# Gate activations as tanh in small pieces, memory operand beside a projection, half of the recurrence's gating inside its last rounds

## What was changed

- Sigmoid of `f_b`, `g_a`, `g_b` is computed as 0.5 + 0.5 tanh(x/2): tanh on ScalarE in pieces of two tiles (128x512), one fill after they are projected, and the 0.5s folded into the operations that use the result. The two silus go one each behind the second and fourth tile of `br_attn`.
- `fmix` brings `f_b` into its decay two tiles at a time in the fills; `hprep` keeps one operation.
- The memory operand's gain steps stand behind each `br_attn` tile and no longer after all of them.
- `hgate` of head pairs 0 and 1 stands in rounds 5 and 6 of the second group. Pairs 2 and 3 stay at the end. `HLo` and `GL` exchange their slabs.
- The first half (4 of 8 input tiles) of the three side-by-side products of `br_hgrn` is put ahead of `hg_norm` of pairs 2 and 3, as a step `begin`.

```diff
@@ -124,8 +124,8 @@
         decF, decB = slab("decF", 4, [4, T]), slab("decB", 4, [4, T], F32, SLAB // 2)
         qk = [slab("qk0", 5, [2, 4, T]), slab("qk1", 12, [2, 4, T])]
         KX, VX = slab("KX", 13, [DT, T]), slab("VX", 0, [2, D])
-        HH, HLo = slab("HH", 7, [DT, T], F32R), slab("HLo", 8, [DT, T], F32R)
-        GH, GL = slab("GH", 1, [DT, T], F32R), slab("GL", 2, [DT, T], F32R)
+        HH, HLo = slab("HH", 7, [DT, T], F32R), slab("HLo", 2, [DT, T], F32R)
+        GH, GL = slab("GH", 1, [DT, T], F32R), slab("GL", 8, [DT, T], F32R)
         hres = slab("hres", 3, [DT, T])
         NH, NL = slab("NH", 5, [DT, T], F32R), slab("NL", 6, [DT, T], F32R)
         QX = slab("QX", 7, [DT, T])
@@ -485,33 +485,57 @@
         todo += [("i_b", t, ("tok", ib, t, NX), False) for t in range(0, 8, 2)]
         todo += [(n, t, ("R", d, NX), True) for n, d in (("og_b", og), ("g_a", ga), ("g_b", gb)) for t in range(8)]
 
+        n_gates, filled, mixes = [0], [], []
+
+        def gate_piece(a, fn):
+
+            n_gates[0] += 1
+            steps.append(("gates", {"g": n_lin[0] - 1, "a": a, "fn": fn}))
+            return n_gates[0]
+
+        def gate_pieces():
+
+            while mixes:
+                steps.append(("fmix", mixes.pop(0)))
+            while filled:
+                n, a, t = filled.pop(0)
+                count = gate_piece(a[:, t - 1:t + 1, :], "half")
+                if n == "f_b":
+                    mixes.append({"t": t, "gates": count})
+
         def fill_w():
+            gate_pieces()
             for _ in range(3):
                 if todo:
                     n, t, ev, feat = todo.pop(0)
                     lin_step(n, t, DT, feat, XW, T, ev)
-                    if n == "og_b" and t == 7:
-                        steps.append(("gates", {"g": n_lin[0] - 1, "sig": [fb], "silu": [qb, og]}))
+                    if n in ("f_b", "g_a", "g_b") and t % 2:
+                        filled.append((n, ev[1], t))
 
         attention([head_a(h) for h in range(A_HEADS)], fill_w)
         while todo:
             fill_w()
         att_a_groups = len(groups)
-        steps.append(("gates", {"g": n_lin[0] - 1, "sig": [ga, gb], "silu": []}))
+        gate_pieces()
+        ab_gates = n_gates[0]
         steps.append(("hprep", {}))
 
 
         NM = new_norm(D, T)
         br_ops = operand(AH, AL)
+        ops = []
+        x_done = n_split[0]
         for t in range(8):
             lin_step("br_attn", t, DT, True, br_ops, T, ("gate_a", None))
             sq_step(NM, t, memT[:, t, :], after="mem")
+            gain_step(t, memT[:, t, :], "norm_mem", MH[:, t, :], ML[:, t, :], None, x_done)
+            ops.append(n_op[0])
+            if t == 1:
+                q_gates = gate_piece(qb[:, :, :], "silu")
+            elif t == 3:
+                o_gates = gate_piece(og[:, :, :], "silu")
         rt_step(NM)
         g_br_attn = stage_last["br_attn"]
-        ops = []
-        for k in range(DT):
-            gain_step(k, memT[:, k, :], "norm_mem", MH[:, k, :], ML[:, k, :])
-            ops.append(n_op[0])
         MW = operand(MH, ML, ops=ops)
         kv = [("k_x", t, ("R", KX, NM), True) for t in range(8)] + [("v_x", t, ("tok", VX, t, NM), False) for t in range(0, 8, 2)]
         ROUNDS = LEVELS + 2
@@ -526,7 +550,14 @@
             hg_norms.append(N)
             rt_step(N)
 
-        hg_norms = []
+        hg_norms, hg_ops = [], []
+
+        def hg_gate(pr):
+
+            n_op[0] += 1
+            steps.append(("hgate", {"N": hg_norms[pr], "pr": pr}))
+            hg_ops.extend([n_op[0]] * 2)
+
         defer[0] = True
         hform(0)
         for i in range(2 * ROUNDS):
@@ -545,21 +576,22 @@
                 hg_norm(i - ROUNDS)
             if i in (ROUNDS + 4, ROUNDS + 5):
                 bc_step(hg_norms[i - ROUNDS - 4])
+            if i in (ROUNDS + 5, ROUNDS + 6):
+                hg_gate(i - ROUNDS - 5)
         evac_pending()
         defer[0] = False
         steps.append(("load_again", {}))
         steps.append(("ahead", {}))
+        begun_br = len(steps)
         hg_norm(2)
         hg_norm(3)
-        ops = []
-        for pr, N in enumerate(hg_norms):
-            n_op[0] += 1
-            steps.append(("hgate", {"N": N, "pr": pr}))
-            ops += [n_op[0]] * 2
-            if pr < 2:
-                bc_step(hg_norms[pr + 2])
-        feat8("br_hgrn", operand(HH, HLo, ops=ops), ("gate_b", None))
+        bc_step(hg_norms[2])
+        bc_step(hg_norms[3])
+        hg_gate(2)
+        hg_gate(3)
+        feat8("br_hgrn", operand(HH, HLo, ops=hg_ops), ("gate_b", None))
         together("br_hgrn", range(3))
+        steps.insert(begun_br, ("begin", next(s for kind, s in steps if kind == "lin" and s["stage"] == "br_hgrn")))
 
         def residual(stage, op, kts, gain, H, L, beside=None, ada_each=0):
 
@@ -1054,7 +1086,7 @@
             def linear(s):
                 if "members" in s:
                     if s is s["members"][0]:
-                        side_by_side(s["members"])
+                        side_by_side(s["members"], range(DT // 2, DT) if s["g"] in begun else range(DT))
                 else:
                     products(s, range(DT // 2, DT) if s["g"] in begun else None)
                 if "bc" in s:
@@ -1063,7 +1095,10 @@
             def begin(s):
 
                 begun.append(s["g"])
-                products(s, range(DT // 2))
+                if "members" in s:
+                    side_by_side(s["members"], range(DT // 2))
+                else:
+                    products(s, range(DT // 2))
 
             def products(s, ks):
                 g = s["g"]
@@ -1148,7 +1183,7 @@
                         return X[:, :, k, :] if wide else X[:, 0, k, :]
                     return X[:, k, :]
 
-                for k in range(DT):
+                for k in ks:
                     if op["ops"] is not None:
                         pe.wait_ge(op_ready, op["ops"][k])
                     if "gates" in first:
@@ -1460,10 +1495,10 @@
             def gates_(s):
 
                 after_lin(act, s["g"])
-                for a in s["silu"]:
-                    scal.activation(a[:, :, :], a[:, :, :], ACT.Silu).then_inc(gates_ready, 1)
-                for a in s["sig"]:
-                    scal.activation(a[:, :, :], a[:, :, :], ACT.Sigmoid).then_inc(gates_ready, 1)
+                if s["fn"] == "silu":
+                    scal.activation(s["a"], s["a"], ACT.Silu).then_inc(gates_ready, 1)
+                else:
+                    scal.activation(s["a"], s["a"], ACT.Tanh, scale=0.5).then_inc(gates_ready, 1)
 
             def gain(s):
 
@@ -1602,7 +1637,8 @@
                 chain(vec.tensor_add(lbt[:, 0, :], lbt[:, 1, :], lbt[:, 2, :]))
                 chain(vec.reciprocal(lbt[:, 0, :], lbt[:, 0, :]))
                 chain(vec.tensor_mul(lbt[:, 0, :], lbt[:, 0, :], lbt[:, 1, :]))
-                chain(vec.tensor_scalar(lbt[:, 3, :], lbt[:, 0, :], -1.0, 1.0, ALU.mult, ALU.add))
+                chain(vec.tensor_scalar(lbt[:, 3, :], lbt[:, 0, :], -0.5, 0.5, ALU.mult, ALU.add))
+                chain(vec.tensor_scalar(lbt[:, 1, :], lbt[:, 0, :], 0.5, 0.5, ALU.mult, ALU.add))
                 chain(vec.tensor_sub(lamt[:, 4:5], lamt[:, 3:4], lamt[:, 2:3]))
                 vec.tensor_scalar(lamt[:, 4:5], lamt[:, 4:5], -LAM_INIT, None, ALU.add).then_inc(tables, 1)
 
@@ -1647,12 +1683,14 @@
                     chain(vec.tensor_mul(r, r, O_[:, t, 0:W]))
                     two_parts(H[:, t, :], L[:, t, :], r).then_inc(gate_used, 1)
                 elif ev[0] == "gate_a":
-                    dve.wait_ge(gates_ready, 5)
-                    vec.tensor_mul(ga[:, t, :], ga[:, t, :], bank[:, 0:W]).then_inc(free, 1)
+                    dve.wait_ge(gates_ready, ab_gates)
+                    vec.scalar_tensor_tensor(ga[:, t, :], ga[:, t, :], 1.0, bank[:, 0:W], ALU.add, ALU.mult).then_inc(free, 1)
                 elif ev[0] == "gate_b":
-                    chain(vec.tensor_mul(gb[:, t, :], gb[:, t, :], bank[:, 0:W]))
+                    chain(vec.scalar_tensor_tensor(gb[:, t, :], gb[:, t, :], 1.0, bank[:, 0:W], ALU.add, ALU.mult))
                     chain(vec.tensor_add(gb[:, t, :], gb[:, t, :], ga[:, t, :]))
-                    two_parts(GH[:, t, :], GL[:, t, :], gb[:, t, :]).then_inc(free, 1)
+                    chain(vec.tensor_scalar(GH[:, t, :], gb[:, t, :], 0.5, None, ALU.mult))
+                    vec.scalar_tensor_tensor(GL[:, t, :], gb[:, t, :], 0.5, GH[:, t, :].bitcast(F32),
+                                             ALU.mult, ALU.subtract).then_inc(free, 1)
                 elif ev[0] == "add":
                     dve.wait_ge(x_again, 16)
                     vec.tensor_add(ev[1][:, t, :], ev[1][:, t, :], bank[:, 0:W]).then_inc(free, 1)
@@ -1771,13 +1809,15 @@
 
                 pr = s["pr"]
                 r = r_of(s["N"], 512)
-                dve.wait_ge(hg_out, 4)
+                dve.wait_ge(hg_out, 2 * (pr // 2) + 2)
```

(25 more changed lines are left out.)

## The computation

```python
q_a, k_a, v_a, q_b, f_b, i_b, og_b, g_a, g_b = split_cols(rmsnorm(x, norm_mix_g) @ w_in)
y_a = moba_attention(q_a, k_a, v_a, positions) @ w_br_attn      # 16 heads of 64, causal
# hgrn2, 8 heads of 128:
qh = silu(q_b) * 128 ** -0.5
fg = lb + (1 - lb) * sigmoid(f_b);  kh = 1 - fg
o  = recurrence(qh, kh, i_b, decay fg)
o  = rmsnorm_per_head(o) * hgrn_norm_g * silu(og_b)
y_b = o @ w_br_hgrn
merged = sigmoid(g_a) * y_a + sigmoid(g_b) * y_b
h = x + merged @ w_out
# then h += cross_attention(rmsnorm(h), rmsnorm(mem)), a gated feed-forward layer, a final norm,
# and a second block of two attention layers
```

## Where the time went without the edit

| what | value |
| --- | --- |
| time, median of 3 runs | 1378.54 us (1374.97 to 1380.02) |
| profiled execution: its time, its span | 1372.99 us, 1371.1 us |
| TensorE, busy share of the span | 90% |
| VectorE, ScalarE, GpSimd | 59%, 44%, 4% |
| mean granted TensorE clock | 0.954 |
| TensorE busy, 200 to 225 us (first attention) | 24.78 of 25 us |
| TensorE busy, 225 to 250 us (in it the silu and sigmoid of the branch) | 20.09 of 25 us |
| VectorE busy, 325 to 350 us (first rounds of the recurrence) | 24.24 of 25 us |
| TensorE busy, 420 to 440 us (last rounds) | 12.40 of 20 us |

### Profiler output for the unedited kernel

How to read it: one execution, slowest core, us unless ns; L and a number is a source line. 1 busy time by engine, 2 the same in 40 slices (tenths; PEclk the granted TensorE clock), 3 DMA queues, 4 the chain that set the end, 5 groups by cost and what they waited for, 6 DMA issues and landing times.

```text
span 1371.1 us, 22778 instructions
## 1 busy us (share of the span) xinstructions
PE 1232.6 (90%) x8638; PEld 1109.5 (81%) x8638; DVE 805.8 (59%) x1602; ACT 601.2 (44%) x1093; POOL 54.3 (4%) x51
## 2 busy tenths in 40 slices
PE   4999998988977898999998988999999879998886
PEld 4998897988976897988897987787776679887775
DVE  4755544658846855566566443555566557675563
ACT  4874346452221253433333333655555336564443
POOL 0000000001112000000000000000000000001000
PEclk9999999999978999999999998999999879889998
DMA  6454443442312352367875661121111114322100
GB/s 242 154 170 148 146 151 109 142 138 90 124 62 93 120 179 91 124 246 283 298 273 180 238 250 47 62 72 68 47 62 47 62 38 163 108 77 77 63 32 31
DMA packets 48396, 175.03 MB, mean 128 GB/s; under 512 B 5376, under 2 KB 6016, under 8 KB 47776
## 3 DMA queue, kind: packets, MB, share of 16 engines
q1 hardware_dynamic: 47664, 169.77, 36.0%
q0 software_dynamic: 624, 3.80, 0.8%
HBM read 172.50 MB, written 1.05 MB: 127 GB/s over the span
## 4 chain that ended last, share of the span: by engine, by line
PE 39%; issue 10%; DVE 6%; ACT 3%; POOL 0%; ACTq 0%; DVEq 0%; POOLq 0%
PE lin L1110 8%; PE lin L1112 8%; PE lin L1111 8%; PE score L1245 2%; PE o_bank L1267 2%; PE sum_bank L1208 2%; PE lin L1125 1%; PE lin L1126 1%; PE lin L1127 1%; PE score L1177 1%; DVE probs L1716 1%; ACT w_hi L1377 1%; PE sum_bank L1221 1%; DVE w_lo L1570 1%; PE lin L1161 1%
## 5 line engine op out<-in xcount | busy, mean ns | idle before, releaser
L1570 DVE TENSOR_TENSOR w_lo<-w_raw,w_hi 128x1024 fp32r<-128x1024 f32 (+1 forms) x272 | 328.6, 1214 | 241.0 <-ACT w_hi L1377 199.0
L1377 ACT CAST w_hi<-w_raw 128x1024 fp32r<-128x1024 f32 (+1 forms) x272 | 274.9, 1035 | 106.1 <-PE lin L1112 57.6
L1110 PE MATMUL lin<-XH,w_hi 128*128 128x256 f32 x448 | 130.8, 292 | 3.1 <-DVE w_lo L1570 3.1
L1111 PE MATMUL lin<-XL,w_hi 128*128 128x256 f32 x448 | 128.8, 288 | 0.0
L1112 PE MATMUL lin<-XH,w_lo 128*128 128x256 f32 x448 | 128.7, 287 | 0.0
L1110 PE MATMUL lin<-NH,w_hi 128*128 128x256 f32 x416 | 120.5, 290 | 1.4 <-DVE NL L1696 1.4
L1111 PE MATMUL lin<-NL,w_hi 128*128 128x256 f32 x416 | 117.6, 283 | 0.0
L1112 PE MATMUL lin<-NH,w_lo 128*128 128x256 f32 x416 | 117.6, 283 | 0.0
L1503 ACT ACTIVATE probs<-score,stat 128x512 f32<-128x512 f32 (+1 forms) x88 | 52.9, 606 | 112.3 <-DVE stat L1810 85.5
L1110 PEld LDWEIGHTS lin<-XH,w_hi 128*128 128x128 f32 x448 | 88.0, 196 | 6.1 <-issue 6.1
L1110 PEld LDWEIGHTS lin<-NH,w_hi 128*128 128x128 f32 x416 | 79.5, 191 | 14.5 <-issue 12.6
(11 more groups left out here) (367 smaller groups left out, 3188.9 us busy)
## 6 DMA issues: line engine op xcount, KB each, us to landing
w_raw<-in_ada SPq DMA_DIRECT2D x48, 512.0 KB, 5.4
w_raw<-in_w_out SPq DMA_DIRECT2D x32, 512.0 KB, 3.3
w_raw<-in_gate SPq DMA_DIRECT2D x22, 512.0 KB, 6.2
w_raw<-in_up SPq DMA_DIRECT2D x22, 512.0 KB, 3.6
w_raw<-in_ffn_out SPq DMA_DIRECT2D x16, 512.0 KB, 3.8
w_raw<-in_q SPq DMA_DIRECT2D x16, 512.0 KB, 3.7
w_raw<-in_z SPq DMA_DIRECT2D x16, 512.0 KB, 3.3
w_raw<-in_k SPq DMA_DIRECT2D x10, 512.0 KB, 3.3
```

Source lines behind the costliest of these rows:

```text
L1110: nc.tensor.matmul(bank[:, 0:W], wh, moving(H, kk), start=first, stop=False)
L1111: nc.tensor.matmul(bank[:, 0:W], wh, moving(L, kk), start=False, stop=False)
L1377: scal.copy(w_hi[:, i % HL, 0:n], raw[:, tile["i"] % RAW, 0:n]).then_inc(w_hi_ready, 1)
L1570: vec.tensor_sub(w_lo[:, i % HL, 0:n], raw[:, tile["i"] % RAW, 0:n], w_hi[:, i % HL, 0:n].bitcast(F32)).then_inc(w_lo_ready, 1)
```

## On the chip

Change in run time: +0.46%.

The changed kernel takes 1382.42 us (median of 14 runs), the kernel before 1376.37 us (median of 14). The ratio of their times is 1.0046, 95% interval 1.0032 to 1.0061: about 6 us slower. One of the 14 runs of the changed kernel was in a slow state (1833.6 us at a mean clock of 0.7); it is left out of the ratio, and without it the median is 1382.28 us.

The account below looks back on a forecast made before the run. It took TensorE as the limit in the first attention and VectorE in the recurrence's rounds. About 9.5 us gained in front against 10 to 12 us given back at the end made 1380 us, range 1368 to 1389.

Parts of the forecast that it names:

- about the same: Whole kernel: time within 0.5% of the kernel before, chance 0.53; faster by more 0.27, slower by more 0.20.
- The whole-tile silus and the sigmoid (128x2048 in one operation) hold TensorE for 4.7 us in the first attention, and pieces of tanh do not: First attention: tanh pieces fit ScalarE's idle time, so TensorE's 4.7 us wait goes, with 1 us more for the clock.
- The memory's gain steps beside the projection carry 3.1 us through, the shorter gate step gives 1.3, and the two silus, now inside the projection, cost 0.7: Branch projection and first round: 3.1 us gained by moved gain steps, 1.3 by the gate step, about 0.7 lost to silus.
- Two gatings in rounds without slack make the end 5 us later: Last recurrence rounds: VectorE is busy 7.85 of 8.35 us, so two gatings of 2.7 us each delay the end 5 us.
- Without them the chain of norms shortens by only 0.5 to 1 us: End of the recurrence: the norm chain through TensorE, GpSimd and VectorE, without the two gatings, shortens by only 0.5 to 1 us.
- The begun products hold the norm sums 5 to 8 us, since they stand ahead of them in TensorE's order: End of the recurrence: 36 products and the third weight tile delay norms and the gatings of pairs 2 and 3, 5 to 8 us.
- The strongest way to the other side: End of the recurrence: unseen slack, begun products fill idle TensorE without holding norms; gain stays, about 1369 us; no own chance given.

Follow-up runs that it names:

- the front alone: Changed kernel with its end of the recurrence put back (all four gatings after the last round, no begun products), front changes kept: 1366.54 us, ratio 0.9928 to the kernel before.

## Afterwards

### Why the prediction was right

The forecast was 1380 us, with 1368 to 1389, and "about the same" as the likeliest case; 1382.42 us is inside, and the change is a loss of 0.46%, just within the half per cent (its interval, 0.32 to 0.61%, reaches beyond). The main cause of the outcome is that the reordered end of the recurrence costs more than the front gains. With the end put back and the front kept, the kernel took 1366.54 us, 15.9 us less than the changed one (1382.42) and 10.8 less than the kernel before beside it (1377.37). Both parts of the new end cost. Without the products that it begins ahead of the norm sums the kernel took 1376.27 us, 6.15 less. With the two gatings also moved out of the recurrence's rounds it took 1370.05, another 6.2 less. The remaining 3.5 us to the front alone are not explained.

The steps of the forecast, one by one:

- *The whole-tile silus and the sigmoid (128x2048 in one operation) hold TensorE for 4.7 us in the first attention, and pieces of tanh do not: right.* The wait is gone, and from the first output of the attention (the first copy to `AH`) to the branch projection the changed kernel needs 146.5 us, not 152.1: 5.6 us, where 5.7 was forecast with the clock. All four variants, which share this front, need the same 146.5. There is no table load in front of any tanh piece. The Trainium skill, "ScalarE: Activation LUTs", section "Table sets: the hidden batching unit", has exp and tanh in one table set; the trace agrees.
- *The memory's gain steps beside the projection carry 3.1 us through, the shorter gate step gives 1.3, and the two silus, now inside the projection, cost 0.7: the silus were mis-sized.* TensorE's wait ahead of the first round fell from 4.3 to 1.2 us, and its wait of 1.3 us at the head of the projection is gone. But from the projection's first product to the first `qk` of the recurrence it takes 31.4 us against 31.75, so 4 of these 4.4 us were eaten. The silus sit on ScalarE between the squares that TensorE's sums wait for. Timeline and window of the changed kernel:

```profile
295.73 1.28 ACT L1499 ACT_TABLE_LOAD   x1 [5.61 <-DVE ga L1687]
297.02 1.91 ACT L1499 ACTIVATE qb<-qb 128x2048 f32<-128x2048 f32 x1
...
300.24 0.61 PE L1243 MATMUL sum_bank<-ones,sqr 128*128 128x2 f32 x4 [1.75 <-ACT sqr L1452]
...
309.07 0.61 PE L1243 MATMUL sum_bank<-ones,sqr 128*128 128x2 f32 x4 [0.44 <-ACT sqr L1452]
```

```profile
301.80:305.00 3.20, 3.20 (x19) 3.20 (x18) 1.24 (x2) 0.43 (x2) 0.00 (x0) 0.59 0.72 238
```

  The first silu and its table load make TensorE wait 1.75 us, the second 0.44. Behind the longer wait some 16 products start 0.21 us apart and not 0.12, at a granted clock of half speed: 1.5 us. Together this is 3.7 us, where 0.7 was forecast. The execution without the begun products had the same two waits but kept the full clock behind them (window 300 to 303 us below), and needed 29.9 us for this part and not 31.4, so the 1.5 us are the clock's:

```profile
300.00:303.00 3.00, 3.00 (x28) 3.00 (x27) 2.18 (x5) 0.98 (x3) 0.00 (x0) 1.00 0.56 190
```

  Counted from the first copy to `AH` to pair 1's norm, the front is worth 7.3 us in the traces of the two kernels, not 9.5; by the medians with the end put back it is 10.8. That the silus are the reason for the waits was read from these rows; no run moved them, and no run took the parts of the front one by one.
- *Two gatings in rounds without slack make the end 5 us later: right in kind, too small.* With only the begun products removed, the last copy of the recurrence's output came 17.87 us behind pair 1's norm, the last step that the change leaves where it was; with the gatings moved out of the rounds into VectorE's idle time as well, 9.74. So they cost 8.1 us there, and the medians say 6.2. The gatings themselves are 5.4 us. Most of the rest is the clock, which the forecast left out. TensorE waited 4.1 us for VectorE, and in these rounds its granted clock fell from full to half (2.4 to 1.2 GHz). A pair of value products, which give the recurrence's output, took 0.64 and not 0.39 us, and from the first of them to the last copy 5.2 us passed and not 2.95.
- *Without them the chain of norms shortens by only 0.5 to 1 us: it was even less, 0.3.* With the gatings out of the chain, from the norm sums to the first use of the recurrence's projection it took 17.74 to 17.77 us, against 18.00.
- *The begun products hold the norm sums 5 to 8 us, since they stand ahead of them in TensorE's order: right.* They held them 6.9 us (8.96 against 2.11 us behind the last copy). Of this, 5.9 us are the 36 products, 15 of which started 0.21 us apart and not 0.12, and 1 us is the third weight tile. With half the products the kernel took 1379.57 us, between the 1376.27 of none and the 1382.42 of all.
- The strongest way to the other side, that the last rounds have slack and the begun products only fill an idle TensorE, did not come about in either half.

In the traces the gain was 7.3 us where 9.5 was forecast, and the loss 13.9 where 10 to 12 was. These two errors do not cancel; they add up to 4 to 6 us. That the forecast of 1380 us still lies only 2.4 us off is in part luck. It was counted from 1378.54 us, the median of three runs of the kernel before (its other figure, 1369 us, is that less 9.5), and 14 runs have it at 1376.37. The forecast was a loss of 0.5 to 2.5 us, and 6 were measured. So the mechanism was right, a gain in front that the end gives back, and two sizes were not: the cost of the silus and that of the gatings in the rounds, both with a half clock that the forecast had left out.

### What to carry to other kernels

Before work is put early to shorten a tail, look at two things where it lands: whether the engine that gets it is the one with no idle time there (here VectorE, 7.85 of 8.35 us busy), and what stands behind it in the same engine's order.

An idle gap ahead of a chain of small dependent steps is only worth what fits before the chain's first input arrives. Here 36 products begun just before the norm sums cost 6 us, although they had to be done anyway. TensorE had room for them later, while VectorE gated: the changed kernel, which had done them, waited 3.58 us for the gating there, and from the norm sums on it won back only 1.5 us (16.22 against 17.74 without them).

A long activation, or a table load, hurts where something small behind it on ScalarE is waited for. The silus of 128x2048 made TensorE wait 1.75 and 0.44 us in the projection; the sigmoids, cut in pieces of 128x512 in the attention, cost TensorE nothing that the trace shows.

### What the runs showed that was not expected

- A pause of TensorE can be paid twice. During its wait of 4.1 us for the round behind the first gating the granted clock fell, and it stayed at 0.50 from 424 to 440 us in the changed kernel. From the first value product to the last copy of the output it then took 5.5 us (435.0 to 440.5) and not 2.95 (432.5 to 435.4), with the same instructions. With the gatings elsewhere the longest wait there was 1.4 us, and the clock stayed at 1.00.
- Whether the clock falls is not fixed by the code. In the branch projection all five executions with the new front had the same wait of 1.75 us. Four had a half clock behind it, and one, without the begun products, kept the full clock and was 1.5 us faster in this part. One profile does not tell which of the two a kernel will mostly show.
- The work before the moved part differs between executions: at the first copy to `AH` the kernel before stood at 138.7 us, the five with changed code between 140.3 and 142.2, though that stretch is nearly the same code. A part of it is again the clock. From 31 to 35 us the changed kernel was granted 0.57 on average and the others with changed code 0.57 to 0.73, the kernel before 1.00. With one profile of the kernel before, it is open whether this is chance or an effect of the change. So differences of spans are better read from a mark behind such a stretch.
